# One block for the whole program, and other PSUM banks for the heads' outputs and the projections beside them

## The chip, the cores and the metric

The kernel runs on all 8 NeuronCores of one Trainium2 chip, each with its own share of the 2048 rows; the cores don't talk to each other. The metric is the device time of the slowest core in microseconds (us). A core has TensorE (PE in the profile), VectorE (DVE), ScalarE (ACT), GpSimd (POOL) and SyncE (SP), each with its own instruction stream; they meet in semaphores. All but a few transfers are issued by SP, in program order.

## The reference, cut to what matters

One layer on x (2048 x 1024, float32) with three branches that read the same input through one combined projection:

```python
proj = x @ w_in     # latents c_q 256, c_kv 128, k_rope 32; gate_a; q_b, k_b, v_b, gate_b; q_m, gate_m (512 each)
# A: latent attention, 8 heads, causal softmax; q and k of 64 plain + 32 rotary features, v of 64
q_a  = rms_norm(c_q)  @ w_q_b
kv_a = rms_norm(c_kv) @ w_kv_b
o_a  = softmax_causal(q_full @ k_full.T / sqrt(96)) @ v_a
# B: stick-breaking attention, 8 heads of 64, strictly causal
#    A[t,s] = sigmoid(z[t,s]) * prod_{s<j<t} (1 - sigmoid(z[t,j])),  z = q.k / sqrt(64)
o_b  = A @ v_b
# M: 4 heads of 128 over 256 memory tokens
o_m  = softmax(q_m @ k_m.T / sqrt(128)) @ v_m
y_i  = (o_i * silu(gate_i)) @ w_branch_i                  # i = A, B, M
g    = sigmoid(x @ w_merge_gate + b_merge_gate)           # 3 x 1024
out  = layer_norm(2**0.25 * x + (g_a*y_a + g_b*y_b + g_m*y_m) @ w_out) * ln_gain + ln_bias
```

## The kernel before, in words

Every product is made of float32r parts: a tensor is split by ACT into a high part (a copy) and by DVE into a low part (the difference), and PE runs three passes, high x high, high x low, low x high. Each core computes keys and values of all 2048 tokens itself and attends for its own 256 queries.

The program has five blocks, each opened by a `Scope` of its own. At the end of a block all engines meet; then the scope's semaphores are cleared and another barrier follows (`Scope.__exit__`).

1. The identity matrix, two instructions on POOL.
2. `tokens_and_latents`: four chunks of 512 tokens (n = 0 to 3). Per chunk 4 groups of keys for branch B (PSUM banks `kps`), 4 tiles of 128 tokens for values and latents (`tps`), and, one chunk late, 8 "ups", the keys and values of branch A from the latent (`up(n, o)`, o = 0 to 7). Keys, values and ups leave through staging slots to DRAM: `stage[0..5]`, assigned by `up_slot`; ACT waits in `wait_stage` until the earlier store from a slot has landed. In the last chunk ACT and DVE also split the core's own x and the query weights (`high_own`, `low_own`). Then comes the tail, an order written out by hand (`tail`): the last chunk's ups, the chain that makes the queries of branch A (`chain`: `cq`, `cq_turn`, four `q_up`, four `q_turn`), and 16 quarters of 4 projections ("job", and "end" where ACT reads one, splits a later weight unit and SP loads one more).
3. `attend(soft=True)`: branch A. 8 heads of 5 blocks of scores, pipelined in slots `g`: scores of slot g, the turn (transposes of the weights) 7 slots later, the product with the values 8 slots later. Before the first slot PE runs two whole projections (`PRE`).
4. `attend(soft=False)`: branch B with the same frame, turn after 3 slots. DVE runs the scans of the products, POOL multiplies.
5. `finish`: branch M, the three branch outputs, merge, output projection, layer norm.

The projections beside (`Projection`, 4 in the tail, 16 in the first attention, 24 in the second) turn x into the gates, queries and merge gates. One projection is 24 matmuls of 128 x 256 over one weight unit (512 KB). A planner (`schedule`) cuts them into quarters and deals them out over the slots by the PE time each slot has; a quarter of the next projection never shares a slot with the end of the last, unless it is first in it. In the slot after its end ACT reads the result (`read_job`), after the slot's turned weights (`high`) and, where a head ends, the half of its output (`other`). The units pass a ring: 3 raw buffers, 2 split ones (`Units`); SP's load of unit u waits for the split of unit u - 3, and ACT's split of unit u for its load.

PSUM has 8 banks. In each attention: 3 for scores (`sps`), 2 for turned weights (`tps`), 1 for the head's output (`ops`), 2 for projections (`banks`). PE's product with the values of head h begins when DVE has added the halves of head h - 1 (`summed`); a projection j begins when ACT has read projection j - 2.

SP's order at the start of an attention is: bias, rope rows and keys of the first head, mask, the same of the second head, two weight units, values. In the token stage's tail SP loads units 5 to 8 at the four "end" steps.

## Time and profile before

| | us |
|---|---|
| median of 2 runs (lowest, highest) | 726.22 (725.21, 727.23) |
| the profiled execution's own time | 725.53 |
| its span, slowest core (core 0) | 723.6 |
| spans of the other cores | 706.7 to 720.6 |
| PE busy | 625.7 (86%) |
| DVE busy | 408.7 (56%) |
| ACT busy | 329.8 (46%) |
| POOL busy | 123.6 (17%) |
| mean granted clock of TensorE, cores 0 to 7 | 0.949 to 0.970 of full |

The span is the time from a core's first to its last instruction. A PE that is busy has a matmul in flight; the matmuls overlap, so busy is not peak. The first matmul of the first attention's projections starts at 295.8 us, its first scores at 311.0 us; the second attention's projections at 450.7 us, its first scores at 461.6 us; the end stage's first matmul at 610.4 us. Timelines name the tile that is written, then the tiles read; a bracket shows how long the engine was idle before the instruction and what released it.

### The profile page before, as it was taken

The page shows a single profiled execution, that of the slowest core. Times are in us where ns is not written, and L with a number is a line of the kernel's source. Part 1 is how long each engine was busy: PE and PEld are TensorE (multiplying, and loading weights), DVE is VectorE, ACT ScalarE, POOL GpSimd, SP SyncE. Part 2 cuts the span into 40 slices and gives each one's busy share as a digit, 9 for nine tenths or more (in the row PEclk, how much of TensorE's full clock was granted, in tenths as well). Part 3 has the DMA queues.
Part 4 walks back from the last instruction along what each step waited for, and adds up shares of the span by engine and source line. Part 5 has one row for each costly group of instructions (what it writes and reads, how often), then busy time and mean ns, then how long its engine had stood idle before and what let it go on. Part 6 is the DMA issues. An engine that isn't in the chain of part 4 may idle for free. (4 is left out here: it accounts for less than half of the span.)

```text
span 723.6 us, 10326 instructions; the slowest of 8 cores (706.7 to 723.6 us)
## 1 busy us (share of the span) xinstructions
PE 625.7 (86%) x3964; PEld 573.7 (79%) x3964; DVE 408.7 (56%) x693; ACT 329.8 (46%) x586; POOL 123.6 (17%) x115
## 2 busy tenths in 40 slices
PE   3989999999999787586998877889998987998983
PEld 2879899899899677475888777878887886998963
DVE  2463045045124535326677664499999994777654
ACT  3352044034023434216556674467777664654322
POOL 0000000000000000000001011136566750012650
PEclk9999999999999889879999999889999998999997
DMA  7796279668559969799575534957767623763311
GB/s 186 217 227 166 59 190 218 189 156 238 146 104 292 282 153 267 184 271 254 149 219 164 146 116 116 257 198 234 211 195 218 219 88 124 243 245 117 119 57 58
DMA packets 67409, 131.90 MB, mean 182 GB/s; under 512 B 3872, under 2 KB 37024, under 8 KB 62496
## 3 DMA queue, kind: packets, MB, share of 16 engines
q1 hardware_dynamic: 67360, 131.23, 63.7%
q8 instruction: 32, 0.52, 0.3%
q14 instruction: 17, 0.14, 0.1%
HBM read 95.57 MB, written 35.65 MB: 181 GB/s over the span
## 5 line engine op out<-in xcount | busy, mean ns | idle before, releaser
L601 PE MATMUL tok_ps<-wt_hi,x_hi 128*128 128x320 f32 (+1 forms) x256 | 81.9, 320 | 3.5 <-DVE wt_lo L784 3.5
L603 PE MATMUL tok_ps<-wt_hi,x_lo 128*128 128x320 f32 (+1 forms) x256 | 81.3, 318 | 0.0
L602 PE MATMUL tok_ps<-wt_lo,x_hi 128*128 128x320 f32 (+1 forms) x256 | 81.3, 318 | 0.0
L148 DVE TENSOR_TENSOR wt_hi<-x_raw,wt_hi 128x1024 fp32r<-128x1024 f32 x43 | 58.0, 1354 | 36.7 <-ACT wt_hi L142 36.6
L1379 POOL TENSOR_TENSOR sb_w<-sb_w,sb_keep 128x512 f32<-128x512 f32 x40 | 52.6, 1318 | 72.2 <-DVE sb_keep L1300 55.9
L182 PE MATMUL sb_job_ps<-wk_hi,wt_hi 128*128 128x256 f32 x192 | 57.9, 302 | 4.5 <-PEq L75 4.5
L583 PE MATMUL k_ps<-x_hi,wk_hi 128*128 128x512 f32 x128 | 50.7, 396 | 12.3 <-DVE wk_lo L784 12.3
L183 PE MATMUL sb_job_ps<-wk_hi,wt_hi 128*128 128x256 f32 x192 | 56.7, 295 | 0.0
L184 PE MATMUL sb_job_ps<-wk_hi,wt_hi 128*128 128x256 f32 x192 | 56.7, 295 | 0.0
L601 PEld LDWEIGHTS tok_ps<-wt_hi,x_hi 128*128 128x128 f32 x256 | 48.6, 190 | 4.4 <-DVE wt_lo L784 4.0
L142 ACT ACTIVATE wt_hi<-x_raw 128x1024 fp32r<-128x1024 f32 x43 | 45.2, 1057 | 11.6 <-PE fin_ps L100 4.3
L584 PE MATMUL k_ps<-x_lo,wk_hi 128*128 128x512 f32 x128 | 50.4, 394 | 0.0
L585 PE MATMUL k_ps<-x_hi,wk_lo 128*128 128x512 f32 x128 | 50.3, 393 | 0.0
L602 PEld LDWEIGHTS tok_ps<-wt_lo,x_hi 128*128 128x128 f32 x256 | 48.7, 190 | 0.4
L603 PEld LDWEIGHTS tok_ps<-wt_hi,x_lo 128*128 128x128 f32 x256 | 48.7, 190 | 0.0
L1099 PE MATMUL mla_score<-mla_k_hi,wt_lo 128*128 128x512 f32 (+1 forms) x96 | 34.7, 444 | 12.6 <-DMA mla_k_lo<-kn 12.6
L874 DVE TENSOR_TENSOR v_stage<-tok_ps,v_stage 128x320 fp32r<-128x320 f32 (+1 forms) x32 | 13.4, 423 | 56.1 <-ACT lat_sq L740 43.4
L182 PEld LDWEIGHTS sb_job_ps<-wk_hi,wt_hi 128*128 128x128 f32 x192 | 39.1, 204 | 5.4 <-issue 4.7
L495 POOL MEMSET q_tok<- 128x2048 f32 x1 | 1.8, 1805 | 239.9 <-PE tok_ps L603 239.9
L182 PE MATMUL mla_job_ps<-wk_hi,wt_hi 128*128 128x256 f32 x128 | 37.8, 295 | 4.5 <-PEq L75 4.5
L1300 DVE TENSOR_TENSOR_SCAN sb_keep<-sb_keep,sb_mask 128x512 f32<-128x512 f32 x24 | 38.3, 1594 | 4.4 <-DMA sb_mask<-in_own_key 3.7
L183 PEld LDWEIGHTS sb_job_ps<-wk_hi,wt_hi 128*128 128x128 f32 x192 | 39.2, 204 | 0.5
(288 smaller groups left out, 1738.1 us busy)
## 6 DMA issues: line engine op xcount, KB each, us to landing
x_raw<-in_xT SPq DMA_DIRECT2D x16, 512.0 KB, 6.8
vb<-v_stage SPq DMA_DIRECT2D x16, 512.0 KB, 5.7
mla_v_two<-va SPq DMA_DIRECT2D x8, 1024.0 KB, 7.2
x_raw<-in_w_gate SPq DMA_DIRECT2D x16, 512.0 KB, 4.4
sb_k_hi<-kb SPq DMA_DIRECT2D x16, 512.0 KB, 8.6
sb_v_two<-vb SPq DMA_DIRECT2D x8, 1024.0 KB, 6.2
x_raw<-in_w_own SPq DMA_DIRECT2D x14, 512.0 KB, 7.7
x_raw<-in_w_last SPq DMA_DIRECT2D x13, 512.0 KB, 4.2
```

The lines of the kernel that those rows point to most:

```text
L142: act.activation(self.parts(u)[0], self.raw[u % self.RAW], ACT.Copy).then_inc(self.high_done, 1)
L148: dve.tensor_tensor(lo, self.raw[u % self.RAW], as_f32(hi), ALU.subtract).then_inc(self.low_done, 1)
L182: pe.matmul(bank, wh, xh, start=(k == 0), stop=False)
L183: pe.matmul(bank, wh, xl, start=False, stop=False)
L184: mm = pe.matmul(bank, wl, xh, start=False, stop=(k == KT - 1))
L583: pe.matmul(kps[b][:], wk_hi[:, k, cols], x_hi[:, u, k], start=(k == 0), stop=False)
L584: pe.matmul(kps[b][:], wk_hi[:, k, cols], x_lo[:, u, k], start=False, stop=False)
L585: mm = pe.matmul(kps[b][:], wk_lo[:, k, cols], x_hi[:, u, k], start=False, stop=(k == KT - 1))
L601: pe.matmul(out, x_hi[:, u, k, rows], wt_hi[:, k, cols], start=(k == 0), stop=False)
L602: pe.matmul(out, x_hi[:, u, k, rows], wt_lo[:, k, cols], start=False, stop=False)
L603: mm = pe.matmul(out, x_lo[:, u, k, rows], wt_hi[:, k, cols], start=False, stop=(k == KT - 1))
L1379: pool.tensor_tensor(w[u][:, at:at + B], w[u][:, at:at + B], keep[:, k + 1:k + B + 1], ALU.mult).then_inc(weighted, 1)
```

## The change

All five blocks become one. A `Scope` can be given the whole program's scope: it then uses that one's block, registers its semaphores there, and neither clears them nor raises a barrier at its end. Where a block's end ordered two pieces of work, a wait on a semaphore of the former stage stands now (tuples `Early` and `Former` carry them). The identity is made by POOL inside the token stage.

The token stage has ten staging slots instead of six; slots 6 to 9 lie in halves of `x_hi` and `x_lo` that the last chunk has left. The last chunk's eight ups have a slot each, and two of the chunk before go to slots 8 and 9. SP no longer loads units 5 to 8 in the tail: it sends them behind the first head's rope rows, keys and mask of the first attention. In the second attention SP sends bias, mask, keys of the first and of the second head, each behind waits for the first attention's work on the memory they overwrite; the buffers of the second attention are laid out in another order.

The 8 banks of an attention are dealt out anew: 3 for scores, 2 for turned weights, 2 for heads' outputs, 1 for projections. A head's product with the values waits for the sum of the head two before. A projection waits until ACT has read the one before it. The tail's 4 projections keep two banks.

The diff, cut to its core:

```diff
-    def __init__(self, nc):
-        self.nc, self.ctx, self.sems = nc, ExitStack(), []
+    def __init__(self, nc, whole=None):
+        self.nc, self.ctx, self.sems, self.whole = nc, ExitStack(), [], whole
 
     def __enter__(self):
+        if self.whole is None:
+            self.block = self.ctx.enter_context(self.nc.Block())
+        else:
+            self.block = self.whole.block
         return self
 
     def __exit__(self, *a):
         self.ctx.__exit__(*a)
-        if self.sems and a[0] is None:
+        if self.whole is None and a[0] is None:
             self.nc.clear_and_free_semaphores(self.sems)
             self.nc.all_engine_barrier()
 
@@ -84,11 +90,9 @@
         return -(-self.nc.sbuf_base // 32) * 32
 
     def sem(self, name):
-        self.sems.append(self.nc.alloc_semaphore(name=name))
-        return self.sems[-1]
-
-    def block(self):
-        return self.ctx.enter_context(self.nc.Block())
+        sems = (self.whole or self).sems
+        sems.append(self.nc.alloc_semaphore(name=name))
+        return sems[-1]
...
+        self.banks = banks or [c.ps(n + "job_ps", [P, CH])[:]]
+        self.read = read
...
-            if j >= 2:
-                pe.wait_ge(self.read, j - 1)
+            if self.first + j >= len(self.banks):
+                pe.wait_ge(self.read, self.first + j - len(self.banks) + 1)
...
+            bank = self.banks[j % len(self.banks)][:, 0:NQ]
...
-STAGES = 6
-
-
-def tokens_and_latents(nc, a, scratch, ident, arenas, tiles, ring, project):
+STAGES = 10
...
+        last_stage = [x_hi[:, 0].rearrange("p k s -> p (k s)")[:, b * D:(b + 1) * D].rearrange(
+            "p (l s) -> p l s", l=2) for b in range(4)]
+        extra_stage = [x_lo[:, 0].rearrange("p k s -> p (k s)")[:, b * D:(b + 1) * D].rearrange(
+            "p (l s) -> p l s", l=2) for b in (2, 3)]
...
-            return (4, 5, 2, 3)[o % 4] if n == NCH - 1 else (4, 5, 0, 1, 4, 5, 2, 3)[o]
+            if n == NCH - 1:
+                return (4, 5, 6, 7, 2, 3, 8, 9)[o]
+            return (4, 5, 0, 1, 8, 9, 2, 3)[o] if n == NCH - 2 else (4, 5, 0, 1, 4, 5, 2, 3)[o]
+
+        def stage_of(n, o):
+
+            at = up_slot(n, o)
+            return stage[at] if at < 6 else last_stage[at - 6] if n == NCH - 1 else extra_stage[at - 8]
 
...
-                elif step[0] == "end":
-                    ring.load(sp, step[1] + ring.RING + ring.RAW)
-            for slot in range(STAGES):
-                sp.wait_ge(stage_stored[slot], 16 * sum(s[3] == slot for s in stores))
-            sp.wait_ge(kp_stored, 16 * NCH)
-            for u in range(2):
-                sp.wait_ge(v_stored[u], 16 * TT // 2)
...
+            pool.memset(ident[:], 0.0).then_inc(consts, 1)
+            pool.wait_ge(consts, 3)
+            pool.affine_select(out=ident[:], in_=ident[:], compare_op=ALU.not_equal, fill=1.0, base=0,
+                               pattern=[[-1, P]], channel_multiplier=1).then_inc(consts, 1)
...
+                if up_slot(n, o) >= 6 and n == NCH - 1:
+                    act.wait_ge(own_low, 2)
+                if up_slot(n, o) >= 6 and n == NCH - 2:
+                    act.wait_ge(tok_done, 8 * (NCH - 1))
...
+                    act.wait_ge(stage_stored[9], 16 * sum(s[3] == 9 and s[1] < NCH - 1 for s in stores))
...
+                    act.wait_ge(stage_stored[8], 16 * sum(s[3] == 8 and s[1] < NCH - 1 for s in stores))
...
-        ops = c.ps(n + "o", [P, 2, NQ])
+        ops = [c.ps(n + f"o{u}", [P, 2, NQ]) for u in range(2)]
...
-            fill.load_bias(sp)
             if soft:
+                sp.wait_ge(early.chain_done, 1)
+                sp.wait_ge(early.own_low, 3)
+                sp.wait_ge(early.kp_stored, 16 * NCH)
+                sp.wait_ge(early.stage_stored[4], early.stage_totals[4])
+                sp.wait_ge(early.stage_stored[6], early.stage_totals[6])
+                sp.wait_ge(early.stage_stored[7], early.stage_totals[7])
                 load_rope(0)
-            load_k(0)
-            sp.dma_start(mask[:], mask_in).then_inc(mask_loaded, 16)
-            if soft:
+                load_k(0)
+                sp.dma_start(mask[:], mask_in).then_inc(mask_loaded, 16)
+                for j in range(TAIL_JOBS):
+                    fill.w.load(sp, j + fill.w.RING + fill.w.RAW)
+                sp.wait_ge(early.stage_stored[8], early.stage_totals[8])
+                sp.wait_ge(early.stage_stored[9], early.stage_totals[9])
                 load_rope(1)
-            load_k(1)
-            for j in range(PRE):
-                fill.load(sp, j + fill.w.RING + fill.w.RAW)
-            load_v(0)
+                load_k(1)
+                for j in range(PRE):
+                    fill.load(sp, j + fill.w.RING + fill.w.RAW)
+                sp.wait_ge(early.chain_done, 10)
+                sp.wait_ge(early.stage_stored[0], early.stage_totals[0])
+                sp.wait_ge(early.stage_stored[1], early.stage_totals[1])
+                sp.wait_ge(early.stage_stored[2], early.stage_totals[2])
+                sp.wait_ge(early.stage_stored[3], early.stage_totals[3])
+                sp.wait_ge(early.stage_stored[5], early.stage_totals[5])
+                load_v(0)
+                sp.wait_ge(early.v_stored[0], 16 * TT // 2)
+                sp.wait_ge(early.v_stored[1], 16 * TT // 2)
+            else:
+                fill.load_bias(sp)
+                sp.wait_ge(former.scored, BLOCKS * H)
+                sp.dma_start(mask[:], mask_in).then_inc(mask_loaded, 16)
+                sp.wait_ge(former.turned, (BLOCKS + 1) * (H - 1))
+                load_k(0)
+                sp.wait_ge(former.turned, (BLOCKS + 1) * H)
+                load_k(1)
+                for j in range(PRE):
+                    fill.load(sp, j + fill.w.RING + fill.w.RAW)
+                sp.wait_ge(former.pv_done, GROUPS * H)
+                load_v(0)
...
+                if sc == 0 and soft:
+                    pe.wait_ge(early.chain_out, 10)
+                    pe.wait_ge(early.up_low, 8 * NCH)
                 if sc == 0 and not soft:
                     pe.wait_ge(q_low, 1)
+                    pe.wait_ge(former.freed, BLOCKS * H)
...
+                if at == 0 and not soft:
+                    pe.wait_ge(former.turn_low, (BLOCKS + 1) * H)
...
-                    pe.wait_ge(v_loaded[h % 2], 16 * (h // 2 + 1))
-                    if h:
-                        pe.wait_ge(summed, h)
+                    pe.wait_ge(v_loaded[h % 2], values_were + 16 * (h // 2 + 1))
+                    if h >= 2:
+                        pe.wait_ge(summed, h - 1)
+                    elif not soft:
+                        pe.wait_ge(former.summed, H)
...
-                        mm = pe.matmul(ops[:, :, a:z], values[:, key], turned_w,
+                        mm = pe.matmul(ops[h % 2][:, :, a:z], values[:, key], turned_w,
...
+            sp.wait_ge(former.scored, BLOCKS * H)
+            sp.wait_ge(ring.low_done, ring.units - 1)
             for u in range(units):
+                if u == 4:
+                    sp.wait_ge(ring.low_done, ring.units)
                 w.load(sp, u)
...
+            pe.wait_ge(former.freed, BLOCKS * H)
+            pe.wait_ge(ring.low_done, ring.units)
...
+            act.wait_ge(jobs_done, ring.units - 2)
+            act.wait_ge(mem_loaded, 16)
             for k in range(0, KT, 2):
                 act.activation(m_hi[:, k:k + 2], m_raw[:, k:k + 2], ACT.Copy).then_inc(m_high, 1)
+            act.wait_ge(former.scored, BLOCKS * H)
+            act.wait_ge(former.weighted, BLOCKS * H)
             for u in range(w.RING):
                 w.high(act, u)
+            act.wait_ge(former.pv_done, (BLOCKS - 1) * H)
             act.activation(q_hi[:], q_mem, ACT.Copy).then_inc(q_high, 1)
+            act.wait_ge(former.gated, H)
...
-        with Scope(nc) as s:
-            zeroed, ready = s.sem("ident_zero"), s.sem("ident_ready")
-            block = s.block()
-
-            @block.gpsimd
-            def _(pool):
-                pool.memset(ident[:], 0.0).then_inc(zeroed, 1)
-                pool.wait_ge(zeroed, 1)
-                pool.affine_select(out=ident[:], in_=ident[:], compare_op=ALU.not_equal, fill=1.0, base=0,
-                                   pattern=[[-1, P]], channel_multiplier=1).then_inc(ready, 1)
-                pool.wait_ge(ready, 1)
-
```

## Rows read from the trace of the kernel before

**Rows 1.** Windows: length; PE, PEld, DVE, ACT, POOL busy (count); clock; DMA share; GB/s
```profile
240.00:253.00 13.00, 7.86 (x42) 7.57 (x41) 9.52 (x16) 8.34 (x13) 1.80 (x1) 0.79 0.87 250
253.00:266.00 13.00, 10.77 (x57) 9.17 (x56) 5.71 (x11) 5.19 (x12) 0.00 (x0) 0.81 0.52 125
266.00:291.00 25.00, 20.95 (x144) 20.18 (x144) 12.49 (x32) 9.79 (x22) 0.00 (x0) 0.93 0.92 241
291.00:296.00 5.00, 0.49 (x4) 0.31 (x3) 1.61 (x2) 1.33 (x2) 0.00 (x0) 0.94 0.58 161
296.00:311.00 15.00, 7.17 (x49) 6.97 (x49) 2.45 (x2) 2.66 (x4) 0.00 (x0) 0.73 0.99 227
...
345.00:446.00 101.00, 91.40 (x653) 83.36 (x651) 68.83 (x165) 61.58 (x112) 11.77 (x16) 0.99 0.52 150
...
480.00:560.00 80.00, 74.22 (x523) 67.45 (x524) 79.13 (x74) 58.81 (x106) 48.66 (x35) 0.96 0.65 194
```

**Rows 2.** Timeline of PE: start, duration; in brackets idle before and its releaser
```profile
248.41 1.01 PE L100 MATMUL tok_ps<-wk_lo,wk_hi 128*128 128x256 f32 x3 [5.14 <-DVE wk_lo L801]
...
295.81 0.55 PE L182 MATMUL mla_job_ps<-wk_hi,wt_hi 128*128 128x256 f32 x1 [4.51 <-PEq L75]
...
310.95 0.80 PE L1099 MATMUL mla_score<-mla_k_hi,wt_lo 128*128 128x512 f32 x1 [7.83 <-DMA mla_k_lo<-kn]
```

**Rows 3.** Timeline of ACT, last chunk and tail of the token stage
```profile
241.30 0.60 ACT L670 ACTIVATE arena_b<-k_ps 128x512 fp32r<-128x512 f32 x1 [7.15 <-DMA kn<-arena_b]
...
270.14 0.60 ACT L670 ACTIVATE arena_b<-k_ps 128x512 fp32r<-128x512 f32 x1 [4.20 <-DMA kn<-arena_b]
```

**Rows 4.** Timeline of SP and DVE at the start of the first attention
```profile
295.77 0.50 SPq L1040 DMA_DIRECT2D mla_k_hi<-kp  x1
...
314.54 0.69 DVE L1263 CUSTOM_DVE_ANT_0 mla_w<-mla_score,mla_mask 128x512 f32<-128x512 f32 x1 [8.79 <-DMA mla_mask<-in_mask_soft]
```

**Rows 5.** Timeline of SP at the start of the program
```profile
2.35 0.44 SPq L399 DMA_DIRECT2D x_raw<-in_xT  x1
```

**Rows 6.** Timelines of SP, PE and DVE at the start of the second attention
```profile
448.84 0.33 SPq L136 DMA_DIRECT2D x_raw<-in_w_gate  x1
...
451.06 0.45 SPq L1036 DMA_DIRECT2D sb_k_hi<-kb  x1
...
450.72 0.55 PE L182 MATMUL sb_job_ps<-wk_hi,wt_hi 128*128 128x256 f32 x1 [4.54 <-PEq L75]
...
461.57 0.50 PE L1099 MATMUL sb_score<-sb_k_hi,sb_q_hi 128*128 128x512 f32 x1 [2.60 <-DMA sb_k_hi<-kb]
...
465.34 1.22 DVE L1300 TENSOR_TENSOR_SCAN sb_keep<-sb_keep,sb_mask 128x512 f32<-128x512 f32 x1 [3.66 <-DMA sb_mask<-in_own_key]
```

**Rows 7.** Timelines of ACT, DVE and PE at the start of the end stage
```profile
605.77 1.05 ACT L142 ACTIVATE wt_hi<-x_raw 128x1024 fp32r<-128x1024 f32 x1
...
606.85 1.23 DVE L148 TENSOR_TENSOR wt_hi<-x_raw,wt_hi 128x1024 fp32r<-128x1024 f32 x1 [1.65 <-ACT wt_hi L142]
609.65 2.50 DVE L1736 TENSOR_TENSOR wk_hi<-arena_c,wk_hi 128x512 fp32r<-128x512 f32 x4 [1.58 <-ACT wk_hi L1651]
...
610.40 0.58 PE L1577 MATMUL fin_ps<-wk_hi,wt_hi 128*128 128x256 f32 x1 [5.04 <-DVE wk_hi L1736]
```

**Rows 8.** Projections: PE's first matmul, ACT's read; PE's waits in either attention
```profile
425.71 0.29 PE L182 MATMUL mla_job_ps<-wk_hi,wt_hi 128*128 128x256 f32 x1
...
426.27 1.54 ACT L1210 ACTIVATE arena_a<-mla_job_ps 64x256 f32<-64x256 f32 x4
...
495.21 0.28 PE L182 MATMUL sb_job_ps<-wk_hi,wt_hi 128*128 128x256 f32 x1
...
496.19 0.47 ACT L1212 ACTIVATE merge_gates<-sb_job_ps,sb_job_bias 128x256 f32<-128x256 f32 x1
...
PE mla_o L1136 <- DVE arena_c L1337: 2.4, 2, 1.6
...
PE sb_o L1136 <- DVE arena_a L1337: 1.6, 2, 0.9
```

156 lines of the change are left out of this document (97 added, 59 removed).

## The prediction

> **What bounds the kernel now.** I read the page first: 86% of the span is PE, so the question is where PE stands still. PE is busy 91.40 of 101 us inside the first attention and 74.22 of 80 us in the middle of the second, where DVE has 79.13 of 80 and is the bound [rows 1]. The holes lie at the borders of the stages. The windows [rows 1] show the largest: from 291 to 296 us PE works 0.49 us, from 296 to 311 us 7.17 of 15 us at a clock of 0.73.
>
> PE's timeline [rows 2] names what ends each hole: 5.14 us for the split of the query weights, 4.51 us for the end of the block (the releaser is a sequencer, not data), 7.83 us for the keys of the first head. ACT's timeline [rows 3] shows what is behind the late split: ACT itself sat 7.15 us until a store from a staging slot had landed, and in the tail of the stage 4.20 us more at 270.14, with two shorter waits of the kind after it. The DMA column of [rows 1] is then the important one: 0.87, 0.52, 0.92, 0.58 and 0.99 of the engines' time. DMA is nearly full after 296 us and has gaps before. The same reading at the second border gives the end of a block and then keys and mask [rows 6], at the third the end of a block alone [rows 7].
>
> **Part 1, the start.** The identity is no block of its own any more. The first transfer is issued at 2.35 us [rows 5]; the four constants and the entry stay, and the identity's two POOL instructions and one block end go, estimated as the 2.35 us less about 0.9. POOL has nothing urgent then. I take 1.4 us, bounds 0.5 and 2.0.
>
> **Part 2, tokens to first attention.** Stages 6 to 9 take the last two chunks' stores. The 7.15 us wait at 241.30 goes (its slot becomes 8), so ACT converts the query weights some 7 us earlier and the 5.14 us hole before 248.41 closes; the wait at 270.14 and the two after it go as well, since each of the last eight outputs has its own slot. What is late next is DMA. Up to the landing of the first keys at 310.95 the gaps of the queue sum to 0.13 x 13 + 0.48 x 13 + 0.08 x 25 + 0.42 x 5 + 0.01 x 15 = 12.2 us [rows 1]. The same bytes must move, so earlier stores can close gaps but not more: 12.2 us is the ceiling for the arrival of the keys and of what is loaded after them, whatever PE's holes add up to. They are more: 5.14 + 4.51 + 7.83 = 17.5 us [rows 2].
>
> Not all of it is won. SP now sends keys, rope rows and mask ahead of units 5 to 8, which it had sent during the tail. Unit 5 is needed by the second projection in front of the scores. Queued behind keys (2.1 MB by their shapes) and mask (0.8 MB), it lands some 3.4 MB after the first issue, at the 227 GB/s of this stretch 15 us, as late as the keys did: 295.77 to 310.95 is 15.2 us [rows 2, 4], and the mask needed until 314.54 [rows 4]. Then ACT and DVE split the unit, 1.05 + 1.23 us [rows 7], and PE runs 24 matmuls, which before were done under the keys' wait. This puts the scores some 5 to 7 us behind the keys, but the mask is there by then, and DVE's first pass stood until 314.54, 3.6 us behind the keys, for it. Unit 8 waits for the split of unit 5 and stands ahead of the second head's keys in SP's order; units 6 and 7 are in flight meanwhile. The net of this reordering I set at 1 to 2 us lost, which leaves 10.5 us. Bounds: the ceiling of 12.2 us above; below, the bare block end of 4.5 us less the 2 us.
>
> On the order of landing: the keys need 15.2 us for 2.1 MB, while 3.4 MB pass [rows 1, 4]; so transfers issued together share the engines here. The Trainium skill (DMA: Bandwidth & Descriptors, "Queues, rings and completion order") says that each engine takes descriptors in ring order; by that the keys would be there after their own 2.1 MB, 9.3 us, and the sum would be up to 6 us better. The trace speaks against counting on it.
>
> **Part 3, first to second attention.** PE's block wait is 4.54 us (450.72 less 446.18), then 2.60 us for keys [rows 6]. It looks like 7 us, but SP's program order decides. The last unit load of the first attention waits for the split of unit 21 and is issued at 448.84 in either kernel; the keys of the second stand behind it. They were issued at 451.06 and can now be at 450.2, as the mask is put ahead of them. The key wait grows by what the block wait shrinks. What is won is 0.9 us of issue and a part of the 3.66 us that DVE's first scan waited for the mask at 465.34. I take 2.0 us, bounds 0 and 4.5. The bias of the projections is behind unit 24 too; ACT waits for it before it reads the first projection, and with one bank the second projection waits for ACT. All this lies under the keys.
>
> **Part 4, second attention to the end stage.** PE idles 5.04 us before 610.40. DVE ends the split of the last unit at 606.85 + 1.23 = 608.08 in both kernels. ACT's first copy of the memory tokens fits beside it; DVE's first difference is 2.50 / 4 = 0.63 us, so PE starts at 608.75 instead of 610.40: 1.6 us, bounds 1 and 3 [rows 7]. The weights are also loaded earlier, which hides nothing that waits on this path.
>
> **Part 5, the banks.** With two banks for the heads' outputs, the waits of the value products for the sum of the head before go: 2.4 us in the first attention and 1.6 us in the second [rows 8]. With one bank for the projections, a projection cannot begin before ACT has read the one before. I laid the start of each against the end of ACT's read of its predecessor. An early start is now a stall: 425.71 against 426.27 + 1.54 is 2.1 us, 495.21 against 496.19 + 0.47 is 1.45 us [rows 8]. In the first attention six of 15 pairs overlap, in sum 6.4 us, 0.6 of it in front of the scores; in the second 11 of 23 by 0.1 us or more, in sum 13.3 us, 2.0 of it under the keys. So 5.8 and 11.3 us are exposed. Little of it should last: in the first attention PE stands still for 9.6 of 101 us anyway [rows 1], and those waits come later by what is stalled, most of all behind ACT when ACT is late with the read. In the second DVE is the bound; PE can lose 5.8 of 80 us without DVE noticing, and a slot of 1.45 us lateness is inside what DVE has queued (a scan, a split). I charge 3.4 and 3.6 us against the 2.4 and 1.6 us gained: net 1.0 and 2.0, together 3.0 us lost. Bounds: 4 us won; 17.1 - 4.0 = 13.1 us lost.
>
> A rule speaks against this edit: the Trainium skill (PSUM — Partial Sum Buffer, "Summary: rules for kernel authors") has matmuls run into a different bank than the one being read. If PE stood still for every read of a projection, this would be rival C with its full price.
>
> **Sum.** 1.4 + 10.5 + 2.0 + 1.6 - 3.0 = 12.5 us. The profiled execution's span of 723.6 us becomes 711.1 and its time of 725.5 us 713.0 us. Its time lies 0.7 us below the median of 726.2; I take the mean of 713.0 and 713.7 less a little for the last waits at the stages' ends, which also fall away: **712.5 us**, 1.9% faster. About 2% is what a measurement of this kernel can tell from no change, which is below 711.7 us here, so the forecast stands just on the near side of that line.
>
> **The rivals.**
> A. *The queue is not the limit.* If keys sent first land after their own bytes, 9.3 us instead of 15.2, or transfers take less time when they are spread, PE's holes count: 17.5 + 1.4 + 4.5 + 3 = 26 us, less 3 us, gives 703 us. For it: DMA moved up to 250 GB/s in the windows before 291, so the 227 GB/s after 296 may be the pattern of the key loads and not a limit. Against: the 0.99 share while keys load. Chance 0.17.
> B. *The queue is the limit and fills badly.* The eight stores and the keys of all cores now coincide, or SP's new waits on landed stores keep it from issuing; half of part 2 is won: 5 us less, 717.5 us. For it: the spread between ceiling and floor, and SP stands behind unit 8. Chance 0.24.
> C. *The single bank decides.* Place: every projection of both attentions. Price: all the 17.1 us last, less 4.0, and part 2 gives only its floor: 726.2 - 1.4 - 2.5 - 2.0 - 1.6 + 13.1 = 732 us, slower than before. With that floor it decides from the point where more than 11.5 us of the stalls last; with part 2 in full it never does. Against: DVE's 79.13 of 80 us, which no PE stall of this size can lengthen by itself. Chance 0.05.
> D. *The new order does nothing at the first border*, because each wait is replaced by one of equal length, like at the second: 723 us. Chance 0.06.
>
> **How the numbers follow.** The forecast case, 706 to 716 us, has 0.48. Range: 703 us (A's value) to 723 us (B and D inside), which leaves out C, and the far side of A. Faster by over 2%: A, and half of the forecast case: 0.42. Slower by over 2% (over 741 us) needs more than C: 0.02. Within 2%: 0.56.
>
> **What would show it.** In the changed kernel's profile: no PE wait for the split of the query weights and no ACT wait for a landed store in the tail (part 2); DMA share near 1.0 without a gap from the tail to the second head's keys, first scores about 10 us earlier than 310.95, and a projection just before them (the queue is the limit); PE at the second border waiting for keys about as long as block wait and key wait together, with the unit load still at the head of SP (part 3); PE's idle before the memory keys near 3.4 us (part 4); new PE waits in front of projections, released by ACT, but a distance from first scores to last scores within 3 us of the old in each attention (part 5). The prediction is wrong if first scores come over 14 us or under 6 us earlier, or if either attention gets longer by more than 4 us.

## The result, and the profile after

The changed kernel takes 716.94 us (median of 11 runs, 714.73 to 757.5). The kernel before took 725.91 us beside it (10 runs, 722.87 to 738.59). The ratio is 0.988, with a 95% interval of 0.985 to 0.9905: 1.2% or 9 us faster. The high upper ends come from runs in which one die or both show a lower granted clock (0.81 on cores 0 and 1 in the run of 757.5 us); ratios leave such runs out. The profiled execution took 714.77 us, its span is 712.4 us on core 4.

Windows of core 4 of the changed kernel (columns as in [rows 1]; a packet counts in the window in which it starts, so a full queue can read a little over 1):

```profile
253.00:266.00 13.00, 12.53 (x60) 10.91 (x61) 9.00 (x21) 6.30 (x14) 0.00 (x0) 0.87 0.97 238
266.00:291.00 25.00, 17.64 (x130) 17.05 (x128) 7.81 (x17) 7.31 (x15) 0.00 (x0) 0.89 1.04 269
291.00:296.00 5.00, 0.43 (x2) 0.43 (x3) 1.69 (x2) 2.31 (x3) 0.00 (x0) 0.50 0.55 221
296.00:311.00 15.00, 15.00 (x98) 13.68 (x98) 5.75 (x11) 3.05 (x5) 0.00 (x0) 0.90 0.97 235
```

Against [rows 1] the DMA share from 253 to 266 us rose from 0.52 to 0.97 and from 266 to 291 us from 0.92 to 1.04: the gaps of the queue are closed, but for one at 291 us, at 0.55. From 296 to 311 us PE works all 15 us instead of 7.17.

Timelines of the changed kernel's core 4 at the first border, PE, ACT and SP together in order of time, with the first transfer of the program:

```profile
0.74 0.44 SPq L419 DMA_DIRECT2D x_raw<-in_xT  x1
...
250.40 0.38 ACT L714 ACTIVATE q_rot<-tok_ps 128x256 f32<-128x256 f32 x1 [3.37 <-DMA va<-x_lo]
253.47 0.50 PE L104 MATMUL k_ps<-lat_hi,up_w_hi 128*128 128x512 f32 x1 [4.04 <-DVE lat_lo L813]
...
278.24 0.71 SPq L145 DMA_DIRECT2D kv_w_raw<-in_w_own  x1
...
293.20 1.06 ACT L151 ACTIVATE wt_hi<-kv_w_raw 128x1024 fp32r<-128x1024 f32 x1 [10.08 <-DMA kv_w_raw<-in_w_own]
295.54 0.33 SPq L145 DMA_DIRECT2D kv_w_raw<-in_w_own  x1
295.57 0.58 PE L191 MATMUL mla_job_ps<-wk_hi,wt_hi 128*128 128x256 f32 x1 [9.20 <-DVE wt_hi L157]
295.97 0.45 SPq L1082 DMA_DIRECT2D mla_k_hi<-kp  x1
300.04 0.63 PE L1171 MATMUL mla_score<-mla_k_hi,wt_lo 128*128 128x512 f32 x2
```

Unit 5 is issued at 278.24, 15 us before ACT can split it. PE stands 9.20 us for it, in place of the block's end and the keys of [rows 2]. SP stands from 280.1 to 295.54 at unit 8, which waits for that split, and the second head's keys stand behind it: the hole in the DMA share. ACT still waits for a store, at 250.40, now the one from slot 9. PE's 4.04 us behind it are not all the store's: at the same place of the kernel before, where ACT waits for no store, PE stood 2.23 us (core 0):

```profile
260.17 0.50 PE L100 MATMUL k_ps<-lat_hi,up_w_hi 128*128 128x512 f32 x1 [2.23 <-DVE lat_lo L788]
```

So the new wait costs PE 1.8 us here, and 0 to 2.1 us on the other cores.

The first transfer starts 1.6 us earlier than in [rows 5]. For the rest one execution on one core is thin, as the cores differ by 13 us, so I lay the two profiled executions against each other by stretches, each the mean over the eight cores, from the start of the first or last matmul of the tiles named to the next, in us:

| stretch | before | after | change |
|---|---|---|---|
| start to the first matmul of `cq` | 244.2 | 239.1 | -5.1 |
| to the first attention's first projection | 44.3 | 39.2 | -5.1 |
| to its first scores | 14.7 | 17.7 | +3.0 |
| its first to last scores | 109.3 | 105.9 | -3.4 |
| to its last projection | 26.7 | 27.6 | +0.9 |
| to the second attention's first scores | 14.4 | 15.3 | +0.9 |
| first to last scores | 125.3 | 125.7 | +0.4 |
| to its last projection | 17.8 | 18.8 | +1.0 |
| to the end stage's first matmul | 5.3 | 3.7 | -1.6 |
| to the end | 112.8 | 112.0 | -0.8 |
| span | 714.7 | 704.9 | -9.8 |

The gain lies ahead of the first attention's last score (10.6 us), and in the end stage (2.4 us). In between 3.2 us are lost. These are one execution of each kernel: two kernels below whose code is the same in a stretch can differ in it by 1 to 1.5 us, and by up to 3 us in the two stretches ahead of the first projection.

The queue's own gaps can be summed as the prediction did, one minus the DMA share, here from 230 us to the first scores and as a mean over the cores. They sum to 9.4 us before and to 3.2 us in the changed kernel. 6.2 us of gaps closed and 1.6 us of earlier start make 7.8 us, and the first scores come 7.2 us earlier.

At the second border the changed kernel's core 4 shows (timelines of SP, ACT, PE, DVE):

```profile
438.49 0.33 SPq L145 DMA_DIRECT2D x_raw<-in_w_gate  x1
438.86 0.43 SPq L176 DMA_DIRECT2D sb_job_bias<-in_b_gate  x1
439.34 0.43 SPq L1120 DMA_DIRECT2D sb_mask<-in_own_key  x1
439.81 0.45 SPq L1078 DMA_DIRECT2D sb_k_hi<-kb  x1
443.23 0.47 ACT L1298 ACTIVATE merge_gates<-sb_job_ps,sb_job_bias 128x256 f32<-128x256 f32 x1 [2.36 <-DMA sb_job_bias<-in_b_gate]
443.85 0.55 PE L191 MATMUL sb_job_ps<-wk_hi,wt_hi 128*128 128x256 f32 x1 [4.34 <-ACT merge_gates L1298]
451.13 0.50 PE L1171 MATMUL sb_score<-sb_k_hi,sb_q_hi 128*128 128x512 f32 x1 [1.82 <-DMA sb_k_hi<-kb]
452.98 1.23 DVE L1390 TENSOR_TENSOR_SCAN sb_keep<-sb_keep,sb_mask 128x512 f32<-128x512 f32 x1 [0.95 <-ACT sb_keep L1251]
```

The unit load still heads SP's queue (438.49), and the keys follow 1.3 us behind it instead of 2.2 us [rows 6]. But they need 11.3 us from issue to first scores instead of 10.5, the wait for ACT's read (4.34 us) stands in the hole as well, and DVE no longer waits for the mask. PE's waits over the whole span, by line, same core:

```profile
PE sb_job_ps L191 <- ACT merge_gates L1298: 11.8, 7, 4.3
PE mla_job_ps L191 <- DVE wt_hi L157: 9.2, 1, 9.2
...
PE fin_ps L1681 <- DVE wk_hi L1847: 3.5, 1, 3.5
PE mla_job_ps L191 <- ACT arena_a L1296: 3.1, 2, 2.1
...
PE mla_job_ps L191 <- ACT arena_b L1296: 2.8, 4, 1.7
```

The waits for ACT's reads of projections (11.8, 3.1 and 2.8 us) are new; the waits of the value products for the sum of the former head [rows 8] are gone from the changed kernel's list. The wait at the third border is 3.5 us instead of 5.04 [rows 7].

### The profile page after: what moved, and what is told of

It reads as the page before. It is cut to its first block, busy times and chain, and to the rows that moved or that the text cites. A ratio compares the mean times of both kernels' runs of the same rounds, so it can differ in the third digit from the quotient of the medians.

```text
span 712.4 us, 10235 instructions; the slowest of 8 cores (699.3 to 712.4 us)
## 1 busy us (share of the span) xinstructions
PE 623.0 (87%) x3964; PEld 571.5 (80%) x3964; DVE 407.4 (57%) x693; ACT 330.8 (46%) x586; POOL 122.8 (17%) x115
## 4 chain that ended last, share of the span: by engine, by line
PE 49%; DVE 16%; DMA 16%; ACT 8%; issue 6%; POOL 3%; SPq 2%; POOLq 0%; DVEq 0%; ACTq 0%
PE tok_ps L620 5%; PE tok_ps L622 5%; PE tok_ps L621 5%; DMA kv_w_raw<-in_w_kv 4%; DMA sb_k_hi<-kb 4%; DVE wt_hi L157 3%; DMA x_raw<-in_w_own 3%; PE k_ps L604 3%; PE k_ps L602 3%; PE k_ps L603 3%; PE fin_ps L104 3%; PE k_ps L104 3%; DVE sb_keep L1390 2%; DVE sb_keep L1386 2%; DMA kv_w_raw<-in_w_own 2%
## 5 line engine op out<-in xcount | busy, mean ns | idle before, releaser
L191 PE MATMUL sb_job_ps<-wk_hi,wt_hi 128*128 128x256 f32 x192 | 57.8, 301 | 15.0 <-ACT merge_gates L1298 11.8
L602 PE MATMUL k_ps<-x_hi,wk_hi 128*128 128x512 f32 x128 | 50.9, 398 | 10.6 <-DVE wk_lo L809 10.6
L192 PE MATMUL sb_job_ps<-wk_hi,wt_hi 128*128 128x256 f32 x192 | 55.9, 291 | 0.0
L193 PE MATMUL sb_job_ps<-wk_hi,wt_hi 128*128 128x256 f32 x192 | 55.9, 291 | 0.0
L191 PEld LDWEIGHTS sb_job_ps<-wk_hi,wt_hi 128*128 128x128 f32 x192 | 38.1, 198 | 19.2 <-issue 18.8
L191 PE MATMUL mla_job_ps<-wk_hi,wt_hi 128*128 128x256 f32 x128 | 39.4, 308 | 15.6 <-DVE wt_hi L157 9.2
L151 ACT ACTIVATE wt_hi<-x_raw 128x1024 fp32r<-128x1024 f32 x43 | 45.2, 1057 | 13.1 <-DMA x_raw<-in_w_own 5.0
L191 PEld LDWEIGHTS mla_job_ps<-wk_hi,wt_hi 128*128 128x128 f32 x128 | 26.4, 206 | 18.5 <-DVE wt_hi L157 9.4
L1390 DVE TENSOR_TENSOR_SCAN sb_keep<-sb_keep,sb_mask 128x512 f32<-128x512 f32 x24 | 36.4, 1517 | 4.4 <-ACT sb_keep L1251 4.4
L192 PEld LDWEIGHTS sb_job_ps<-wk_hi,wt_hi 128*128 128x128 f32 x192 | 38.2, 199 | 0.3
```

Of the source, the lines that this page charges most:

```text
L191: pe.matmul(bank, wh, xh, start=(k == 0), stop=False)
L192: pe.matmul(bank, wh, xl, start=False, stop=False)
L193: mm = pe.matmul(bank, wl, xh, start=False, stop=(k == KT - 1))
L602: pe.matmul(kps[b][:], wk_hi[:, k, cols], x_hi[:, u, k], start=(k == 0), stop=False)
L1390: dve.tensor_tensor_scan(row, row, mask[:, b * B:(b + 1) * B][:, ::-1], first, ALU.mult, ALU.add).then_inc(scanned, 1)
```

## The experiments

Ratios are to the kernel before on the same chip. The changed kernel itself was run once more beside the three kernels of the first experiment.

> The changed kernel again, beside the others on one chip, as their zero point. Both theories: ratio to the kernel before 0.985 to 0.991 (the first timing gave 0.9877), about 717 us. If it lies outside, the others are read against this run and not against the first.

Measured: 0.986 (0.980 to 0.991), which agrees with the first measurement.

**The parts of the change.** Three kernels take it apart. The first is the changed kernel with the old banks (diffs are cut to what matters):

```diff
-        self.banks = banks or [c.ps(n + "job_ps", [P, CH])[:]]
+        self.banks = banks or [c.ps(n + f"job_ps{u}", [P, CH])[:] for u in range(2)]
-        ops = [c.ps(n + f"o{u}", [P, 2, NQ]) for u in range(2)]
+        ops = [c.ps(n + "o", [P, 2, NQ])] * 2
-                    if h >= 2:
-                        pe.wait_ge(summed, h - 1)
+                    if h:
+                        pe.wait_ge(summed, h)
...
```

> The changed kernel with the PSUM banks dealt out as before (one for the heads' outputs, two for the projections), all else kept. Theory 1, the single projection bank costs: the stalls of PE in front of projections go (in the changed kernel's trace 11.8 us of them in the second attention alone), of which 2 to 3 us lie on the path: 714 to 715 us, ratio about 0.984. The head waits for the sum of the head before come back and are inside that. Rival, the banks are neutral because DVE and the keys bound the attentions: 716.5 to 717.5 us. Rival 2, two output banks were the gain: 719 to 720 us.

Measured: 713.27 us, ratio 0.983 (0.978 to 0.987). The second also goes back to six staging slots:

```diff
-            if n == NCH - 1:
-                return (4, 5, 6, 7, 2, 3, 8, 9)[o]
-            return (4, 5, 0, 1, 8, 9, 2, 3)[o] if n == NCH - 2 else (4, 5, 0, 1, 4, 5, 2, 3)[o]
+            if n == NCH - 1:
+                return (4, 5, 2, 3)[o % 4]
+            return (4, 5, 0, 1, 4, 5, 2, 3)[o]
...
```

(and the waits for the stores from slots 6 to 9 go, as there are none.)

> One block for the program and nothing else: banks as before, and the token stage's ups in slots 0 to 5 as before (so ACT's waits for landed stores are there again); the loads keep the changed kernel's order. Theory 1, the queue of transfers limits the first border: its gaps come back with the waited stores, some 4 to 6 us of the win at the first scores are lost against a1, giving 719 to 721 us, ratio about 0.991. Rival, the block ends alone are the win: 715 us as a1.

Measured: 719.25 us, ratio 0.992 (0.988 to 0.9965). The third is the kernel before with the new banks alone:

```diff
-        self.banks = banks or [c.ps(n + f"job_ps{u}", [P, CH]) for u in range(2)]
+        self.banks = banks or [c.ps(n + "job_ps", [P, CH])[:]]
...
-            if j >= 2:
-                pe.wait_ge(self.read, j - 1)
+            if j >= len(self.banks):
+                pe.wait_ge(self.read, j - len(self.banks) + 1)
...
-        ops = c.ps(n + "o", [P, 2, NQ])
+        ops = [c.ps(n + f"o{u}", [P, 2, NQ]) for u in range(2)]
...
-                    if h:
-                        pe.wait_ge(summed, h)
+                    if h >= 2:
+                        pe.wait_ge(summed, h - 1)
...
```

> The kernel before with the new banks alone (two for the heads' outputs, one for the projections beside in both attentions; the tail's projections keep two). Theory 1: 2 to 3 us slower than before, 728 to 729 us, ratio about 1.004, with PE waits in front of projections released by ACT's reads and both attentions about 1 us longer. Rival, neutral: ratio 0.999 to 1.001. Rival 2, a gain in the first attention (its stretch from first to last scores was 3.4 us shorter on the mean of the cores in the changed kernel): 723 us, ratio 0.996.

Measured: 728.69 us, ratio 1.004 (1.001 to 1.0075). So the steps are 1, 0.992 (one block and the new orders), 0.983 (ten slots), 0.988 or 0.986 (banks). The banks alone cost 0.4% or 3.0 us on the old kernel, and 2 to 3.6 us on the new one. On the old kernel the interval leaves out 1; on the new one the intervals with either banks overlap (0.978 to 0.987 against 0.980 to 0.991 on the same chip).

The step from six slots to ten is as large by the ratios as the one before it, 0.9% against 0.8%. The profiled executions say more on what each did (means over the cores). With six slots ACT waits for landed stores as long as before, 12.6 us between 225 and 290 us against 12.8; on core 4 of that kernel, in this window:

```profile
ACT arena_b L693 <- DMA kn<-arena_b: 10.1, 4, 5.2
ACT k_stage L693 <- DMA kn<-k_stage: 5.6, 2, 3.1
```

Yet the first attention's last score comes 7.4 us earlier than before already; with ten slots, and 3.3 us of such waits, 10.3 us earlier. So one block and the new orders bring 7.4 of these us, and the slots 2.9, at the first scores 3.1, where 4 to 6 were expected. The queue's gaps up to the first scores sum to 9.4 us before, 6.7 with six slots and 3.4 with ten, so this reading of the queue holds in the steps too: with 1.6 us for the start it gives 4.3 and 7.6 us for the first scores, and they come 4.2 and 7.3 us earlier. One block alone, with the loads in their old order, was not run.

In the kernel with the old banks PE's waits on core 4 hold, among others:

```profile
PE sb_score L1171 <- DMA sb_k_hi<-kb: 9.1, 2, 8.6
...
PE mla_o L1212 <- DVE arena_c L1427: 2.4, 2, 1.6
PE sb_o L1212 <- DVE arena_a L1427: 2.2, 3, 0.9
```

The value products' waits are back at their old size. The wait for ACT at the second border is now a wait for keys, 8.6 us in one piece, and the hole is as long (16.0 us against 15.3): there the single bank was free, as forecast.

**Unit 5 ahead of keys and mask**, on the changed kernel:

```diff
+                fill.w.load(sp, fill.w.RING + fill.w.RAW)
                 load_rope(0)
                 load_k(0)
                 sp.dma_start(mask[:], mask_in).then_inc(mask_loaded, 16)
-                for j in range(TAIL_JOBS):
+                for j in range(1, TAIL_JOBS):
```

> The changed kernel, but SP sends weight unit 5 ahead of the first head's rope rows, keys and mask instead of behind them; nothing else moves. In the changed kernel PE waits 9.2 us for the split of unit 5 in front of the first scores. Theory 1, the queue of transfers is the limit: that wait goes, but PE then waits for the keys (2 to 5 us) and for the third head's keys; the first scores come 4 to 8 us earlier, the last scores of the first attention 2 to 4 us, the time is 713 to 715 us, ratio about 0.984. Rival, the wait of 9.2 us is lost in full: 708 us, ratio 0.976. Rival 2, nothing, as the keys land later by one unit and decide: 717 us.

Measured: 720.05 us, ratio 0.989 (0.985 to 0.993): theory 1 missed, and rival 2, nothing won, is what came. The stretch from first projection to first scores fell from 17.7 to 9.2 us, and the stretch of the scores rose from 105.9 to 114.2: the wait was removed and all of it came back. Core 1 of this kernel shows where (PE, ACT, DVE):

```profile
287.69 0.73 PE L1172 MATMUL mla_score<-mla_k_hi,wt_lo 128*128 128x512 f32 x2 [3.12 <-DMA mla_k_lo<-kn]
294.12 1.06 ACT L151 ACTIVATE wt_hi<-x_raw 128x1024 fp32r<-128x1024 f32 x1 [1.79 <-DMA x_raw<-in_w_own]
295.21 1.23 DVE L157 TENSOR_TENSOR wt_hi<-x_raw,wt_hi 128x1024 fp32r<-128x1024 f32 x1 [1.90 <-ACT wt_hi L151]
296.35 0.68 DVE L1354 CUSTOM_DVE_ANT_0 mla_w<-mla_score,mla_mask 128x512 f32<-128x512 f32 x1
```

In DVE's program the splits of units 6 and 7 stand ahead of its first pass over the scores, and these two units are now the late ones. Over the cores the first scores come at 290.5 us instead of 295.9, but DVE's first pass at 299.0 us instead of 298.7. The wait of 9.20 us looked like the largest thing to win and was worth nothing: in either order keys, mask and units 5 to 7 have all to land before DVE's first pass.

**The second attention's keys ahead of the last two units**, on the changed kernel:

```diff
                 load_k(1)
-                for j in range(PRE):
+                for j in (-2, -1, *range(PRE)):
                     fill.load(sp, j + fill.w.RING + fill.w.RAW)
```

(and the first attention no longer loads its last two units itself.)

> The changed kernel, but at the end of the first attention SP sends bias, mask and the keys of the second attention's first two heads ahead of the last two weight units (23 and 24), which wait for the splits of units 20 and 21. Theory 1, SP's program order put the keys behind those waits and took the win of the second border: from the last projection of the first attention to the first scores of the second 15.3 us (mean of the cores) become 9 to 10 us, and the time falls by 4 to 6 us to 711 to 713 us, ratio about 0.981. Rival, the order of SP does not matter because the projections in front (bias, single bank) take as long: under 1.5 us, 716 us.

Measured: 713.86 us, ratio 0.981 (0.977 to 0.985). The hole at the second border shrank from 15.3 to 9.3 us, the stretch of scores behind it grew from 125.7 to 128.7. Where the rest went shows on core 1 (timelines of PE, ACT, DVE):

```profile
435.32 0.40 PE L1173 MATMUL sb_score<-sb_k_hi,sb_q_hi 128*128 128x512 f32 x1
440.18 1.06 ACT L151 ACTIVATE wt_hi<-kv_w_raw 128x1024 fp32r<-128x1024 f32 x1 [4.18 <-DMA kv_w_raw<-in_w_gate]
441.14 0.58 ACT L1253 ACTIVATE sb_keep<-sb_score 128x512 f32<-128x512 f32 x1
441.27 1.22 DVE L157 TENSOR_TENSOR wt_hi<-kv_w_raw,wt_hi 128x1024 fp32r<-128x1024 f32 x1 [6.76 <-ACT wt_hi L151]
442.41 1.22 DVE L1392 TENSOR_TENSOR_SCAN sb_keep<-sb_keep,sb_mask 128x512 f32<-128x512 f32 x1
```

The scores are there at 435.3, but ACT's program has the split of a unit ahead of their read, and that unit is now the late one: 5.8 us pass until ACT takes the scores up. It is the same pattern as with unit 5. A kernel with the splits moved behind the scores was not run.

**Both of the last two edits, with the old banks:**

> One block, ten slots, banks as in the kernel before, unit 5 ahead of the first keys and the second attention's keys ahead of units 23 and 24. If the three steps are independent (banks 2 to 3 us, unit 5 some 3 us, keys some 5 us) the time is 704 to 707 us, ratio 0.972. If the old banks and the earlier keys win the same idle time at the second border, 708 to 710 us.

Measured: 711.54 us, ratio 0.978 (0.973 to 0.983): a miss, since unit 5 adds nothing to the other two. And without the early unit 5:

> The changed kernel with the old dealing of banks (one for the heads' outputs, two for projections) and with the second attention's keys sent ahead of the last two weight units of the first; unit 5 stays where the change has it. Theory (three causes that add: the banks cost about 0.4%, the keys behind unit 24 about 0.5 to 0.7%, unit 5 first nothing): each of the two edits alone gave 0.983 and 0.981 of the kernel before against 0.9877 for the change, so the pair should give 0.976 to 0.979, 708.5 to 711 us, the same as the kernel that moved unit 5 as well. Rival (the early unit 5 did part of that kernel's 0.978): 0.980 to 0.984, 711 to 715 us. Rival (banks and keys hide each other, since the hole at the second border holds both the wait for the bias and the wait for the keys): 0.981 to 0.983, no better than the better of the two.

Measured: 710.79 us, ratio 0.976 (0.9735 to 0.979). The early unit is worth nothing here either. Banks and keys add: 0.981 to 0.976 is the banks' price for the third time, 3.6 us, though these intervals overlap too; what bears the price is that all three comparisons have one sign and nearly one size.

**More bytes in the queue**, on the changed kernel:

```diff
                 sp.dma_start(mask[:], mask_in).then_inc(mask_loaded, 16)
+                sp.dma_start(nc.dram_tensor("spare_rows", (P, 3 * B + 4), F32).ap(), mask_in).then_inc(spare_copied, 16)
```

> The changed kernel with a transfer more: behind the first head's keys and mask a copy of the mask, 0.79 MB, from memory to memory, which nothing needs. Theory (the queue is the limit at the first border): every byte in the queue ahead of unit 5 and of the second head's keys delays them, at 227 GB/s by 3.5 us; unit 5's split, the first scores and the last score of the first attention come 2.5 to 5 us later, and the whole is 719 to 722 us, ratio 0.990 to 0.995. Rival (the queue is not the limit, the keys' pattern or SP's order is): less than 1 us later, 716 to 717.5 us, ratio 0.986 to 0.988.

Measured: 720.11 us, ratio 0.989 (0.986 to 0.992). That doesn't tell the theories apart, as it holds values of both. The trace speaks for the first. PE's waits at the border, core 2 of this kernel:

```profile
PE mla_job_ps L191 <- DVE wt_hi L157: 12.6, 1, 12.6
```

On that core it was 7.7 us in the changed kernel, on core 4 it went from 9.2 to 12.3. From first projection to last score the mean over the cores is 126.3 us against 123.6: 2.7 us for 0.79 MB, where 227 GB/s would give 3.5. In two kernels that have the changed kernel's code and banks in this stretch (keys ahead of the last units; mask behind the keys) it is 123.0 and 123.4 us; in two with the old banks that don't differ from each other there it is 125.4 and 122.6 us. So the 2.7 us point the theory's way and don't prove it.

**Unit 8 behind the second head's keys**, on the changed kernel:

```diff
-                for j in range(TAIL_JOBS):
+                for j in range(TAIL_JOBS - 1):
                     fill.w.load(sp, j + fill.w.RING + fill.w.RAW)
...
                 load_rope(1)
                 load_k(1)
+                fill.w.load(sp, TAIL_JOBS - 1 + fill.w.RING + fill.w.RAW)
```

> The changed kernel with one load moved: unit 8, whose load waits for the split of unit 5, stands behind the second head's keys instead of ahead of them. Theory (the queue of transfers is full up to the third head's keys except for the gap that SP's wait for unit 5's split makes, DMA share 0.75 from 290 to 300 us on core 4): the gap closes, the second head's keys land 3 us or more earlier, the third head's wait goes, and the last score of the first attention comes 1 to 2.5 us earlier: 714 to 716 us, ratio 0.984 to 0.986. Rival (the transfers share the engines, so unit 5 lands later when the second head's keys run beside it, and PE waits for its split in front of the first scores): first scores 2 to 4 us later, last score unchanged within 1 us, 716 to 718 us, ratio 0.987 to 0.990.

Measured: 712.97 us, ratio 0.980 (0.977 to 0.983), better than either theory had it. SP's timeline and the windows on core 4:

```profile
270.21 0.60 SPq L145 DMA_DIRECT2D kv_w_raw<-in_w_own  x1
270.86 1.46 SPq L145 DMA_DIRECT2D x_raw<-in_w_own  x2
272.41 0.69 SPq L1082 DMA_DIRECT2D mla_k_hi<-kp  x1
...
287.39 0.33 SPq L145 DMA_DIRECT2D kv_w_raw<-in_w_own  x1
...
280.00:290.00 10.00, 2.58 (x12) 2.58 (x13) 2.45 (x2) 2.39 (x3) 0.00 (x0) 0.50 1.02 309
290.00:300.00 10.00, 10.00 (x59) 8.96 (x59) 3.15 (x7) 1.89 (x4) 0.00 (x0) 0.85 1.00 261
```

The second head's keys (272.41) are issued 2.2 us behind unit 5 and not 17.7. The DMA share stays at 1.00 to 1.02 through PE's hole, where the changed kernel has 0.75 from 290 to 300 us. PE's wait for unit 5 did grow on this core, to 11.3 us, as the rival said; yet the first scores moved by 0.2 us only, and the stretch of scores shrank from 105.9 to 103.2. That is 2.5 us. The ratio fell by 0.006 to 0.008, 4 to 6 us; the difference is not located. On the best kernel below the same move takes the ratio from 0.976 to 0.972, 3.8 us on one chip.

**The best of all**, old banks, keys ahead and unit 8 behind:

> All three edits on the changed kernel: old dealing of banks, the second attention's keys ahead of the last two units, unit 8 behind the second head's keys. Theory (the edits add): 0.974 to 0.977, 707 to 709.5 us, 1 to 2.5 us under the same kernel without the edit to unit 8. Rival (unit 5 gets late beside the second head's keys): the same as without that edit or up to 1 us over it, 0.977 to 0.980.

Measured: 707.03 us, ratio 0.972 (0.969 to 0.975): 2.8% faster than the kernel before and 1.6% faster than the change as made.

**The mask behind the keys**, at the second border of the changed kernel:

```diff
-                sp.dma_start(mask[:], mask_in).then_inc(mask_loaded, 16)
                 sp.wait_ge(former.turned, (BLOCKS + 1) * (H - 1))
                 load_k(0)
+                sp.dma_start(mask[:], mask_in).then_inc(mask_loaded, 16)
```

> The changed kernel with the second attention's mask issued behind the first head's keys, as in the kernel before, and not ahead of them. In the changed kernel the keys are issued 31.9 us after the first attention's last score (31.8 before) and first scores come 11.0 us behind them, against 9.3 before (means over the cores). Theory (the 0.79 MB of the mask ahead of the keys stretch their flight): the distance from the keys' issue to the first scores falls to 9.3 to 10 us, the first scores come 1 to 1.5 us sooner, and DVE's first scan then waits for the mask again, 2 to 3.5 us behind the scores instead of 2.2; since the scans bound this attention, the whole moves by less than 1 us: ratio 0.984 to 0.988, 715 to 718.5 us. Rival (the longer flight comes from the bank and from executions that differ by a microsecond): the flight stays at 10.5 us or more, first scan 1 to 2 us later than in the changed kernel, ratio up to 0.990. Rival (first scores decide, not the scan): 1 to 2 us faster on the whole, ratio about 0.984.

No ratio could be given here; cores 0 to 3 of the two profiled executions are compared (mean granted clock 0.96 to 0.97 in both). Core 1 of this kernel (SP, PE, DVE), then of the changed kernel:

```profile
435.27 0.45 SPq L1078 DMA_DIRECT2D sb_k_hi<-kb  x1
...
436.38 0.57 SPq L1122 DMA_DIRECT2D sb_mask<-in_own_key  x1
...
444.78 0.72 PE L1171 MATMUL sb_score<-sb_k_hi,sb_q_hi 128*128 128x512 f32 x1
447.73 1.23 DVE L1390 TENSOR_TENSOR_SCAN sb_keep<-sb_keep,sb_mask 128x512 f32<-128x512 f32 x1
```

```profile
434.87 0.45 SPq L1078 DMA_DIRECT2D sb_k_hi<-kb  x1
...
446.94 0.50 PE L1171 MATMUL sb_score<-sb_k_hi,sb_q_hi 128*128 128x512 f32 x1 [2.11 <-DMA sb_k_hi<-kb]
448.80 1.23 DVE L1390 TENSOR_TENSOR_SCAN sb_keep<-sb_keep,sb_mask 128x512 f32<-128x512 f32 x1 [1.26 <-ACT sb_keep L1251]
```

From the keys' issue to the first scores it is 9.5 us against 12.1 here; over the four cores 9.6 us against 11.5, and 9.6 in the kernel before. The first scan comes 43.4 us behind the first attention's last score, against 45.0. The mask ahead of the keys did lengthen their flight, by 1.9 us: the theory held. The landings on record say it more directly. In the changed kernel the mask lands 2.3 us ahead of the first of the keys' transfers (mean of eight cores); behind the keys it lands 5.5 us after it. What the order is worth in time was not measured.

## Where the prediction was right, and where it was wrong

The forecast was 712.5 us and 1.9% (13.7 us); measured are 716.9 us and 1.2% (9.0 us), inside the range and inside 2%, but just outside the forecast case of 706 to 716 us. The number lies nearest to rival B's 717.5 us, and that is chance: B has half of part 2 lost, and part 2 came almost whole. By the prediction's steps:

**Part 1** (1.4 us): the first transfer is issued 1.61 us earlier. The size held.

**Part 2** (10.5 us, and 1.0 us of part 5 against it): at the first attention's last score 10.6 us are won, against 1.4 + 10.5 - 1.0 = 10.9. The reading that the queue of transfers is the ceiling and PE's holes are not held: filling the largest hole alone gave nothing, more bytes made it longer, closing the gap that SP's wait left made the kernel faster, and the gaps closed add up to what the first scores gained. Three details were off. The first scores come 7.2 us earlier (mean; 10.9 us between the slowest cores of the two executions), not 10; the rest arrives in the stretch of scores, which is 3.4 us shorter where up to 3 was forecast. What brought the gain is not what part 2 put it down to, the earlier stores: with all of ACT's waits for landed stores kept, 7.4 of the 10.6 us were there. That the size came out so close is in part luck. And "no ACT wait for a landed store in the tail" was wrong: the change's own wait for slot 9 holds ACT 3.37 us on core 4 and costs PE 1.8 us there, and was not priced. The projection just ahead of the scores, late by its unit, came as forecast; so did SP's stand at unit 8, which I had set at 1 to 2 us with the rest of the reordering. The experiment gives it 2.5 us in the stretch, more in the ratio. The ten slots give 0.9% by the ratios, 2.9 us of the 10.6 by the profiled executions.

**Part 3** (2.0 us won) is the step that failed, and not in size but in sign: the first scores come 1.8 us later after the first attention's last score (42.9 us against 41.1), the first scan 0.7 us later (45.1 against 44.4). The prediction had the order of SP right and then took the flight of the keys as given. Two things ate its gain. The last projection of the first attention ends 0.9 us later for its single bank, and with it the split that unit 24 waits for (30.6 us against 29.6), which cancels the 0.9 us of issue. With the old banks the split is back at 29.6 us and the keys are issued at 31.2 us instead of 31.8, but the first scores come only 0.2 us sooner (42.8 against 42.9), so this is the smaller cause. And mask and bias, put ahead, took the queue from the keys, 1.7 us of flight; the mask that DVE had waited for is early now, but the scores that it belongs to are late. I counted the mask's gain without its price.

**Part 4** (1.6 us, idle near 3.4): 1.6 us, and an idle of 3.46 us. The end stage's remaining 0.8 us were not in the sum; the forecast took some 0.8 us off for "the last waits at the stages' ends" without working it out.

**Part 5** (3.0 us lost): 3.0 us on the old kernel, 2 to 3.6 us on the new. The stalls themselves were laid out well: 6.4 and 13.3 us in the two attentions, and 6.4 and 12.1 us of PE's waits for ACT's reads in the kernel before with the new banks alone (mean over the cores). Of the 17.1 us called exposed 7.0 were charged, and that share held; it was a judgement and not worked out. Each attention of the changed kernel loses 0.9 to 1.0 us in its last stretch, between the last scores and the last projection; the rest of the price is not located there. In the kernel before with the new banks alone the stretches from the first attention's first scores to the second's last projection hold all of it, 3.3 us: 0.6 and 0.4 us in the first attention's scores and last stretch, 1.3 us at the second border and 1.0 us in the second's last stretch. The Trainium skill's rule to run matmuls into another bank than the one being read (PSUM — Partial Sum Buffer, "Summary: rules for kernel authors") speaks against the edit. Here a semaphore keeps PE off the one bank until ACT has read it, so the price is PE's wait: it goes the way the rule points, and 3.0 us is about a quarter of rival C's 13.1 us. That most stalls fell into slack that PE had is the likely reason; it was not tested.

So the sum missed by 2.7 us in the mean span (12.5 against 9.8): 3.8 us from part 3, less the 0.8 us at the end and some tenths each elsewhere. The slowest core's span, from which the sum was taken, fell by 11.2 us, 723.6 to 712.4, but the slowest core of one execution is a thin figure: the same execution took 714.77 us, 2.2 us under the median of the runs. Of the rivals, B named a true mechanism, SP behind unit 8, as a loss on top of the 1 to 2 us charged.

On the order of landing the text had spoken against the Trainium skill's ring order (DMA: Bandwidth & Descriptors, "Queues, rings and completion order"). The traces bear the text out only in part. On core 0 of the kernel before, unit 8, which was issued just ahead of the keys, lands at 297.5 us, the four transfers of the first head's keys at 302.5, 304.9, 307.5 and 310.9, and the mask at 314.4: all in the order of issue. It is so nearly everywhere: of about 1200 pairs of neighbouring transfers of SP that are in flight together, over the eight cores, 15 land the other way round in the kernel before and 7 in the changed one. Of the 3.4 MB that passed while the keys flew, 2.1 MB are theirs, up to 0.5 MB unit 8's, and only the rest, 0.8 MB or a little more, can be of what was issued behind them. So the order of issue does decide who lands first, which the text did not count on, while later bytes do move beside. The mask's place shows both: 0.79 MB ahead of the keys cost them 1.9 us, where 227 GB/s would give 3.5.

## What to carry to other kernels

Where the queue of transfers is full across a border, don't price the longest wait there; price the gaps of the queue, and look what SP stands behind in them: one load moved behind four others won more than a wait of 9 us removed. A transfer moved ahead is paid for by the one behind it, so write both into the sum. And when data come early, check that the consumer's own program order lets it take them: here ACT and DVE had a late unit's split ahead of early scores, at both borders.

## What the runs showed of the hardware

Behind the hole at the second border PE's granted clock is low, and the next projection pays for it. Windows of core 4 of the changed kernel, two projections of 24 matmuls each, before and after the 4.34 us of idle at the second border:

```profile
436.40:439.50 3.10, 3.10 (x24) 2.90 (x24) 1.69 (x2) 2.61 (x2) 0.00 (x0) 1.00 0.50 169
443.85:449.30 5.45, 5.45 (x24) 5.16 (x24) 1.23 (x1) 0.80 (x1) 0.00 (x0) 0.51 1.03 221
```

The same work takes 3.10 us at a granted clock of 1.00, the 2.4 GHz level, and 5.45 us at 0.51, the 1.2 GHz level: 2.35 us on top of the 4.34 us of idle. Here both lay under the keys' flight; where they do not, a stall costs more than its own length.
